# Index stage: query tiles in falling order, the sample tile in the middle, its eight streams scored among a later tile's projection

### What is the reference?

```python
# 1024 prompt frames (8 tiles of 128) and 8 running streams of 16 new frames (together one tile of 128)
a = rms_norm(x, g_pre_mix)
rq, rk, rv, rg, aq, ak, av, iq, ik, iw = split(a @ w_in)
# the indexer, 8 heads of 64; for a stream the keys are its 256 cached ones and its 16 new ones
idx   = relu(einsum('bqhd,bsd->bqhs', iq, ki_all) * 64 ** -0.5)
score = einsum('bqhs,bqh->bqs', idx, iw * 8 ** -0.5)
sel   = top_k(where(admissible, score, -inf), n_sel)   # used by the attention, after the index stage
# then: retention and selected attention, output projection, MLP with squared ReLU
```

### What was edited?

The query tiles are taken in the order 7, 6, 5, PT, 4, 3, 2 in place of 2 to 7 and PT. The streams' work is spread over steps, one for each chunk, counted from the first chunk of the projection two places behind PT's (tile 3's), where no prompt tile's units stand. The loop over the places is one longer (nine): its last two, which have no projection, score tiles 3 and 2. The streams use two of the three score banks, chosen by where the units stop. ScalarE splits weight chunks 20 to 23 after its loop, as before; GpSimd makes the new keys of streams 2 to 7 ahead of the low parts of chunks 20 to 23, where it made them behind.

```diff
-    QT = list(range(2, PT)) + [PT]
+    QT = [7, 6, 5, PT, 4, 3, 2]
+    STREAMS_AT = QT.index(PT) + 2
-        if not 2 <= n < NQ + 1:
+        if not 2 <= n < NQ + 2 or QT[n - 2] == PT:
             return range(0)
...
+    step_of = lambda n, c: DC * (n - STREAMS_AT) + c
+    turn_at = {(s if s >= 2 else s - 4): s for s in range(STREAMS)}
+    keep_at = {(s if s >= 2 else s - 3): s for s in range(STREAMS)}
+    low_at = {(s if s >= 2 else s - 2): s for s in range(STREAMS)}
+    score_at = {(s if s < 2 else s + 2): s for s in range(STREAMS)}
+    weigh_at = {(s + 1 if s < 2 else s + 2): s for s in range(STREAMS)}
+    sum_at = {s + 3: s for s in range(STREAMS)}
+    copy_at = STREAMS + 3
...
+        sx = [ix[(before_streams + 1 + k) % 3] for k in range(2)]
...  ScalarE
-            for n in range(NQ + 1):
+            for n in range(NQ + 2):
...
             for c in range(4, DC):
                 ring.split_hi(act, 2 * DC + c)
-            for s in range(2, STREAMS):
-                keep_past(s)
...  GpSimd
-            for c in range(2 * DC, 3 * DC):
+            for c in range(2 * DC, 2 * DC + 4):
                 ring.split_lo(pool, c)
             for s in range(2, STREAMS):
                 new_keys(s)
+            for c in range(2 * DC + 4, 3 * DC):
+                ring.split_lo(pool, c)
...  TensorE, in turn_queries
+                if n + 1 >= STREAMS_AT:
+                    pe.wait_ge(p_kept_lo, 2 if n + 1 == STREAMS_AT else STREAMS)
...  TensorE, in past_turn
+                pe.wait_ge(q_kept, 2 * (STREAMS_AT - 1 if s < 2 else STREAMS_AT))
...  TensorE, in the loop over places and chunks
+                    k = step_of(n, c)
+                    if k in turn_at:
+                        past_turn(turn_at[k])
+                    if k in score_at:
+                        past_score(score_at[k])
+                    if k in sum_at:
+                        past_sum(sum_at[k])
                     for j in group(n, c):
...
+                        if before_streams < j < before_streams + 3:
+                            pe.wait_ge(s_weighted, STREAMS - 2 + j - before_streams)
```

More of the change, by code:

```diff
@@ L382, in index_block @@
     ck_pf, cv_pf, ci_pf, ck_sf, cv_sf, ci_sf = caches
-    QT = list(range(2, PT)) + [PT]
+    QT = [7, 6, 5, PT, 4, 3, 2]
     NQ = len(QT)
+    STREAMS_AT = QT.index(PT) + 2
     units_of = lambda t: [(t, h, c0, min(512, P * (t + 1) - c0)) for h in range(HEADS)
                           for c0 in range(0, P * (t + 1), 512)]
-    units = [x for t in range(2, PT) for x in units_of(t)]
+    units = [x for t in QT if t != PT for x in units_of(t)]
     NU = len(units)
     def group(n, c):
-        if not 2 <= n < NQ + 1:
+        if not 2 <= n < NQ + 2 or QT[n - 2] == PT:
             return range(0)
@@ L397, in group @@
         return range(first + c * size, first + (c + 1) * size)
+    before_streams = sum(len(units_of(t)) for t in QT[:QT.index(PT)])
+    step_of = lambda n, c: DC * (n - STREAMS_AT) + c
[6 more added lines that the diff above has]
+    copy_at = STREAMS + 3
     with ExitStack() as ctx:
@@ L567, in keep @@
                     else:
-                        if n >= 2:
-                            act.wait_ge(scored, group(n, DC - 1)[-1] + 1)
+                        last = [m for m in range(2, n + 1) if m % 2 == n % 2 and group(m, 0)]
+                        if last:
+                            act.wait_ge(scored, group(last[-1], DC - 1)[-1] + 1)
                         out, src = iqT[:, n % 2, heads], tq[k][:].rearrange("p (h i) -> p h i", h=4)
@@ L577, in keep_past @@
                 nc.scalar.activation(kiT[0][:, s % 2, 0:PAST], tq[s % 2][:, 0:PAST], ACT.Copy).then_inc(p_kept, 1)
-            for n in range(NQ + 1):
+            for n in range(NQ + 2):
                 for c in range(DC):
-                    if c == 2 and n >= 1:
+                    if c == 2 and 1 <= n <= NQ:
                         keep(n - 1)
-                    if n == NQ and c in (5, 6):
-                        keep_past(c - 5)
+                    if step_of(n, c) in keep_at:
+                        keep_past(keep_at[step_of(n, c)])
                     for j in group(n, c):
@@ L688, in past_low, with weigh_s @@
                                         kiT[0][:, s % 2, 0:PAST].bitcast(F32), ALU.subtract).then_inc(p_kept_lo, 1)
-            for n in range(NQ + 1):
-                for c in range(DC):
-                    if n == NQ and c >= DC - 2:
-                        past_low(c - DC + 2)
+            def weigh_s(s):
+                if s == 0:
+                    dve.wait_ge(wT_in, 16 * HEADS)
+                dve.wait_ge(s_scored, s + 1)
+                if s >= 2:
+                    dve.wait_ge(s_summed, s - 1)
+                nc.vector.tensor_scalar(rls[:, s % 2, :], sx[s % 2][:, 0:LS], 0.0, wT[:, s:s + 1],
+                                        ALU.max, ALU.mult).then_inc(s_weighted, 1)
+            for n in range(NQ + 2):
+                for c in range(DC):
+                    k = step_of(n, c)
+                    if k in low_at:
+                        past_low(low_at[k])
+                    if k in weigh_at:
+                        weigh_s(weigh_at[k])
+                    if k == copy_at:
+                        dve.wait_ge(s_summed, STREAMS)
+                        nc.vector.tensor_copy(score[PT][:], sm[:, 0:LS]).then_inc(s_copied, 1)
                     for j in group(n, c):
@@ L711, in _ @@
                     low(n)
[L713 to L729, removed]
             dve.wait_ge(s_copied, 3 + PT)
@@ L795, in past_turn, with past_score, past_sum @@
                 nc.tensor.transpose(tq[s % 2][:, P:2 * P], past[:, s % 2, 1, :], ident[:]).then_inc(p_turned, 1)
-            for n in range(NQ + 1):
+            def past_score(s):
+                pe.wait_ge(p_kept_lo, s + 1)
+                pe.wait_ge(p_new, 2 * (s + 1))
+                pe.wait_ge(q_kept, 2 * (STREAMS_AT - 1))
+                if s >= 2:
+                    pe.wait_ge(s_weighted, s - 1)
+                else:
+                    pe.wait_ge(relued, before_streams)
+                for k in range(2):
+                    mm = nc.tensor.matmul(sx[s % 2][:, 0:LS], iqS[:, s], kiT[k][:, s % 2, :],
+                                          start=(k == 0), stop=(k == 1))
+                mm.then_inc(s_scored, 1)
+            def past_sum(s):
+                pe.wait_ge(const_in, 16)
+                pe.wait_ge(s_weighted, s + 1)
+                nc.tensor.matmul(sm[:, 0:LS], spread[:, 112 - NEW * s:240 - NEW * s], rls[:, s % 2, :],
+                                 start=(s == 0), stop=(s == STREAMS - 1)).then_inc(s_summed, 1)
+            for n in range(NQ + 2):
                 if n < NQ:
@@ L814, in _ @@
                             mm.then_inc(ring.used, 1)
-                    if c == 2 and n >= 1:
+                    if c == 2 and 1 <= n <= NQ:
                         turn_queries(n - 1)
-                    if n == NQ and c in (4, 5):
-                        pe.wait_ge(q_kept, 2 * NQ)
-                        past_turn(c - 4)
+                    k = step_of(n, c)
+                    if k in turn_at:
[4 more added lines that the diff above has]
+                        past_sum(sum_at[k])
                     for j in group(n, c):
@@ L829, in _ @@
             pe.wait_ge(relued, NU)
[L830 to L851, removed]
+            pe.wait_ge(s_summed, STREAMS)
 def retention_programs(nc, ctx, wide, narrow, a, sem, ident, a_tile, ring, score, spare, mix, aq_d, st_p, st_s):
```

### What did one profiled run look like?

How to read it: one execution, slowest core, us unless ns; L and a number is a source line. 1 busy time by engine, 2 the same in 40 slices (tenths; PEclk the granted TensorE clock), 3 DMA queues, 4 the chain that set the end, 5 groups by cost and what they waited for, 6 DMA issues and landing times.

```text
span 1668.6 us, 23322 instructions
## 1 busy us (share of the span) xinstructions
PE 1599.8 (96%) x8496; PEld 1381.6 (83%) x8496; DVE 791.2 (47%) x1553; ACT 635.3 (38%) x1312; POOL 468.1 (28%) x406
## 2 busy tenths in 40 slices
PE   5998899999999899999999999999999999999995
PEld 4986677777778678988889999999999999998985
DVE  2367587888785554423443232333333332323237
ACT  4466576766555676642331212111212120212112
POOL 3311364545451152102342222202222201222206
PEclk9999999999999899999999999999999999999998
DMA  6210311111106343114341111001111001111005
GB/s 203 74 43 14 97 34 48 46 39 43 46 15 123 115 118 84 34 64 138 115 139 51 51 51 51 16 35 50 50 50 50 26 24 50 50 50 50 15 24 201
DMA packets 110672, 107.60 MB, mean 64 GB/s; under 512 B 45528, under 2 KB 93048, under 8 KB 110456
## 3 DMA queue, kind: packets, MB, share of 16 engines
q1 hardware_dynamic: 110448, 106.29, 21.4%
q10 hardware_dynamic: 136, 0.20, 0.1%
HBM read 87.09 MB, written 19.38 MB: 64 GB/s over the span
## 4 chain that ended last, share of the span: by engine, by line
PE 81%; DVE 4%; ACT 2%; issue 1%; DMA 1%; POOL 0%; SPq 0%; DVEq 0%; ACTq 0%; POOLq 0%
PE paired L364 13%; PE paired L366 12%; PE paired L365 12%; PE wide L364 10%; PE wide L366 10%; PE wide L365 10%; PE paired L1876 4%; PE wide L1849 2%; PE paired L1860 2%; PE wide L1374 1%; PE wide L1368 1%; PE wide L1371 1%; PE wide L1345 1%; ACT spare L1024 1%; PE paired L1835 1%
## 5 line engine op out<-in xcount | busy, mean ns | idle before, releaser
L2245 POOL TENSOR_TENSOR aT_lo<-raw_u,aT_hi 128x2048 fp32r<-128x2048 f32 x15 | 69.5, 4632 | 575.9 <-ACT aT_hi L2183 575.9
L2287 DVE CAST fT_hi<-rf 128x768 fp32r<-128x768 f32 x48 | 26.8, 559 | 405.0 <-ACT rf L2196 405.0
L2194 ACT ACTIVATE rf<-paired 128x768 f32<-128x768 f32 x24 | 19.5, 814 | 314.4 <-PE paired L366 314.4
L364 PE MATMUL paired<-w_hi,aT_hi 128*128 128x512 f32 x320 | 138.1, 431 | 1.0 <-PEq L399 1.0
L2194 ACT ACTIVATE rf<-wide 128x768 f32<-128x768 f32 x24 | 19.5, 814 | 307.0 <-PE wide L366 307.0
L365 PE MATMUL paired<-w_lo,aT_hi 128*128 128x512 f32 x320 | 128.4, 401 | 0.0
L366 PE MATMUL paired<-w_hi,aT_lo 128*128 128x512 f32 x320 | 128.3, 401 | 0.0
L366 PE MATMUL wide<-nT_hi,aT_lo 128*128 128x384 f32 x368 | 123.2, 335 | 0.0
L364 PE MATMUL wide<-nT_hi,aT_hi 128*128 128x384 f32 x368 | 123.2, 335 | 0.0
L365 PE MATMUL wide<-nT_lo,aT_hi 128*128 128x384 f32 x368 | 123.1, 334 | 0.0
L366 PE MATMUL paired<-nT_hi,aT_lo 128*128 128x384 f32 x352 | 117.9, 335 | 0.0
(11 more groups left out here) (281 smaller groups left out, 3965.8 us busy)
## 6 DMA issues: line engine op xcount, KB each, us to landing
raw_u<-in_w_up SPq DMA_DIRECT2D x16, 1024.0 KB, 5.6
stage<-in_w_down SPq DMA_DIRECT2D x16, 1024.0 KB, 4.8
stage<-in_w_in SPq DMA_DIRECT2D x36, 256.0 KB, 3.4
stage<-mix_scratch SPq DMA_DIRECT2D x9, 512.0 KB, 4.0
h_scratch<-ob_h SPq DMA_DIRECT2D x9, 512.0 KB, 2.9
stage<-h_scratch SPq DMA_DIRECT2D x9, 512.0 KB, 4.1
out<-acc SPq DMA_DIRECT2D x9, 512.0 KB, 2.9
scores<-in_x_prompt SPq DMA_DIRECT2D x8, 512.0 KB, 5.4
```

Source lines behind the costliest of these rows:

```text
L364: nc.tensor.matmul(out, lhs[0], rhs[0], start=first, stop=False)
L2194: nc.scalar.activation(rf[:, b], up[b][:, :, 0:GT], ACT.Relu).then_inc(relued, 1)
L2245: nc.gpsimd.tensor_tensor(wu[1][:, k], raw_u[:], wu[0][:, k].bitcast(F32), ALU.subtract).then_inc(u_lo, 1)
L2287: nc.vector.tensor_copy(fT[0][:, b], rf[:, b]).then_inc(f_hi, 1)
```

### How fast was the old version?

| what | value |
| --- | --- |
| measured time, median of 3 | 1667.63 us |
| profiled execution, its own time | 1670.44 us |
| its span | 1668.6 us |
| PE busy (share of the span) | 1599.8 us (96%) |
| DVE busy | 791.2 us (47%) |
| ACT busy | 635.3 us (38%) |
| POOL busy | 468.1 us (28%) |
| mean granted TensorE clock | 0.982 |

### What was expected?

TensorE was taken to bound the index stage while projections run. Losing the 14.5 us stream tail, less added work and end splits, gains 2 us; a clock fall takes 1 back: 1666.6 us, range 1661.5 to 1671.5.

### Did it help?

Change in run time: +0.47%.

The kernel after takes 1678.57 us (median of 9 runs, 1672.03 to 1681.88) against 1667.52 us for the kernel before (9 runs, 1665.10 to 1670.46). The ratio is 1.0047 with a 95% interval of 1.0030 to 1.0063: slower by 0.47%, or 7.8 us.

A forecast was written before the change was run, and what follows sets the result against it.

The forecast's parts named there:

- the price of the order: Ahead of the last projection's end: streams' matmuls 9.2 us, tile 7's units 1 to 2, waits some 2; end near 154.5.
- the streams' 48 matmuls: Moved among the projections, where TensorE is full: 48 at 0.19 us each, 9.2 us more.
- tile 7's units in place of tiles 2's and 3's: Before the last projection: the units trade places, 1 to 2 us more.
- 2 us for waits: In the new interleaved steps: waits between TensorE, ScalarE and VectorE cost some 2 us more.
- GpSimd's splits would stand alone: At the stage's end: splits of chunks 20 to 23 start 3 us before VectorE ends, take 6.5, end at 172.5.
- The scores of tiles 3 and 2: Behind the last projection, which ends near 154.5: VectorE finishes these tiles near 169.
- VectorE's backlog: Behind the last projection: 2.5 us of VectorE work left over before the last tiles' units.
- The sixteen additions: VectorE behind the last projection: eight units at 0.84 us and eight narrower ones at an estimated 0.68.
- The way to slower that was named: At retention's start: clock halved for 8 us, costing 4, plus 2 us of stalls: 1671.6 us; slower by over 0.2%: 0.23.
- The stalls: In the interleaved steps, within the slower case: 2 us more waiting than estimated.

### Why was the prediction wrong?

**The main cause.** The sample tile in the middle of the order leaves a projection with no prompt units beside it and, as there are seven projections and six tiles of units, puts one tile more behind the last projection. With the new order alone, the streams still behind it one after the other, the stage was 6.6 us longer than before, of 7.8 us for the whole change. With the prompt tiles falling but the sample tile last it was 0.9 us longer; with the sample tile in the middle and the tiles rising, 5.7 us longer. So it is the middle place, not the falling order, that costs. The streams among the projections were meant to fill that hole. They took 10.5 us away behind the scores (14.37 to 3.84) and brought 12.3 us in ahead of the last query tile's low part (65.41 to 77.70), with the tail 0.5 us shorter: 1.3 us of loss on top. Counted in this order, the 7.8 us are 0.9 for the falling order, 5.7 for the middle place and 1.3 for the streams; of the 5.7 an estimated 1.6 is a stretch at half clock in the one profile of the order alone.

**The step that failed is the price of the order, by counting TensorE's matmuls.** The prediction held that TensorE bounds the stage while projections run. It summed 9.2 us for the streams' 48 matmuls, 1 to 2 us for tile 7's units in place of tiles 2's and 3's, and 2 us for waits: some 13 in all ahead of the last projection's end. Measured to that end, from VectorE's low part of the second query tile (the mark behind the accidents of the first 50 us; a low part is the second half of a tile's split into high and low), the part grew by 20.2 us (55.04 to 75.25). Behind it the prompt tiles' scores were to be 3.5 us shorter (18 to 14.5), as tiles 3 and 2 are narrower than tile 7; they were 1.2 us shorter (18.5 to 17.3). The rest, up to the retention stage, was to be some 11 us shorter and was 11.2. So the measured 7.8 us are 20.2 less 1.2 less 11.2. By these terms the new order alone was to gain about 2 us, and alone it lost 6.6; the streams were to pay for themselves, and lost 1.3.

What the count of matmuls left out is TensorE's idle time. Up to the last low part its busy time grew by 11.75 us (58.32 to 70.07, some of it at half clock), near what was counted; its idle time grew from 0.3 to 7.6 us, where 2 were allowed. Some 3 us of it are waits that end 0.1 us behind one of VectorE's low parts, and 3.5 us are one wait that ended with late keys. Before, TensorE was full because a tile's units stood beside each of those projections and, with the narrow tiles among them, VectorE kept up. The number of matmuls is conserved by a new order, and their density is not.

**Late keys alone cost more than the 2 us allowed.** The keys of stream 2 are asked for on the DMA queue behind a weight load that waits for GpSimd, and the split it waits for now falls where the streams begin. TensorE stood 3.5 us and then worked at half clock, at 0.50 from 140 to 144 us. With the keys asked for ahead of that load the clock stayed at 1.00 and the stage was 3.7 us shorter, 4.1 us over before.

**Behind the last projection one term held and one did not.** That GpSimd's splits would stand alone for 3.5 us behind the last score held (3.84 us up to the retention stage's first matmul). The scores of tiles 3 and 2 were to end 14.5 us after the last projection and ended after 17.3. VectorE's backlog was the 2.5 us forecast (2.45). The sixteen additions were to take 12.2 us and took 14.9: VectorE stood 1.56 us ahead of tile 3's units, its low part of 0.6 us was not in the sum, and tile 2's eight took 6.3 us in place of 5.4, the last of them 1.44 us instead of 0.62 beside a GpSimd subtraction.

**The splits could not simply be moved.** Made inside the last projection, they freed the end of the stage (3.84 to 0.65 us) and lengthened the four VectorE additions beside GpSimd's subtractions by 3.5 us in all, so that the stage took 96.9 us against 96.4.

**The way to slower that was named** was a halved clock at the start of the retention stage, 4 us, with 2 us of stalls. The clock did start at 0.50 there, yet from the retention stage's first matmul to the end of the span both kernels take the same within 0.4 us (1493.5 and 1493.9). The stalls were the better half of that sentence, and too small: with the 2 us of the sum it allowed 4 us of waits, and TensorE's idle time up to the last low part grew by 7.3.

### What carries over to other kernels?

Before reordering a pipeline of two interleaved streams of work, write down which piece stands beside which, place by place, and take for each place at least the longer of the engines (tile 5's place took 13.39 us in the kernel after, with TensorE busy for 12.07 and VectorE for 11.46); a sum of one engine's instructions held here only while every place had something beside it that kept up. The piece without a partner was 5.7 us cheaper at the end than in the middle, in either direction of the others. And work moved earlier asks for its operands earlier: follow its DMA queue back to what the queue waits for at the new time.

### What did the runs show of the hardware?

- A VectorE addition of two SBUF operands that began while GpSimd subtracted (four subtractions of 1.34 us) took 0.8 to 0.9 us longer: 1.68 and 1.57 us instead of 0.75 at 512 elements, 1.26 and 1.18 instead of 0.35 at 128. The ten additions between them were not longer. Moved beside VectorE, GpSimd's time was paid there. The kernel before shows it too, without being changed for it: the last addition of tile 7 took 1.57 us, with a GpSimd subtraction beside it, and the eight before it 0.74 or 0.75.
- TensorE's clock fell to 1.2 GHz (granted 0.50) during a wait of 3.5 us and stayed there for most of the next 6 us of dense work; with waits of 1.2 and 0.8 us in the same stretch it held 2.4 GHz. The Trainium skill ("TensorE: Matmul & The Clock Gate", Part 1) has activity release a throttle that is on by default. The trace agrees in that the grant came back to 1.00 while TensorE worked (busy for 2.00 of each 2 us from 142 to 148).
- The length of one wait did not tell whether the clock falls. It fell after 3.06 us (at 44 us, in the kernel after) and after 2.24 us (with the order alone), and held 1.00 after 2.87 us at the place of that first wait, in the run with the keys asked for earlier. Together with a weight load that landed 1.6 us later, such a stretch set one profile 3.3 us back in code that the change does not touch, so single spans of this kernel are not to be compared without a mark behind it.
